# Full mix products of the first block ahead of the shift, with the shift as a later correction of two rows

### What does this kernel compute?

```python
mod_x = (silu(c) @ w_ada + b_ada)[:, None, :]          # six vectors of 2048
sh1, sc1, ga1, sh2, sc2, ga2 = jnp.split(mod_x, 6, axis=-1)
hx = rmsnorm(x, g_norm_mix) * (1 + sc1) + sh1           # x: 512 tokens x 2048
hg = hx.reshape(1, 512, 4, 512)                         # 4 groups of 512 channels
f  = jnp.fft.fftn(hg, axes=(1, 3), norm='ortho').real   # over tokens and channels
x  = x + ga1 * (f.reshape(1, 512, 2048) @ fno_w_out)
h  = rmsnorm(x, g_norm_ffn) * (1 + sc2) + sh2
x  = x + ga2 * (square(relu(h @ w_ffn_in)) @ w_ffn_out) # 2048 -> 8192 -> 2048
return rmsnorm(x, g_final)
```

### What was edited?

The products of the first four units (one block of 512 columns) no longer wait for the shift. They are taken with `fe` as it is without the shift, and what the shift and the Nyquist term add to the two rows concerned is kept in `w_rows` and enters by `row_part`, now 16 rows for each of the two signs, and by `row_end`, now four products. `row_part` of the first four units is done after all four units' products. The first two mix loads stand further ahead in the queue, there are six mix buffers in place of four (the two new ones are taken once, for units 4 and 5, from the spare buffers of the `w_ada` units), and VectorE makes the sums of a unit two units ahead of the products in its loop. The small product that sums the shift by groups takes sums made by VectorE first. The lists that deal out the other units, the combinations and the updates are set anew.

```diff
@@ -54,6 +54,7 @@
     PICK = FIRSTS + 4
     BLOCK = 4
     SHARE = 4
+    SUMS_LEAD = 2
 
     SHIFT1, SCALE1, GATE1, SHIFT2, SCALE2, GATE2 = range(6)
     units = [("seq",)] + [("ada", SCALE1, k) for k in range(DT)]
@@ -67,15 +68,17 @@
     shift2 = [("shift2", b, q) for b in range(D // S_COLS) for q in range(DT // S_ROWS)]
     others = [("ada", j, k) for j in (GATE1, SCALE2) for k in range(DT)]
     others[-LATE:-LATE] = shift2[:early_shift2]
-    between = [3, 2, 3, 3, 3, 2] + [2] * 6 + [3] * 3 + [LATE]
+    between = [1, 3, 3, 3, 3, 3] + [3, 3, 2, 3, 3, 2, 3, 2] + [0, LATE]
     assert sum(between) == len(others)
-    runs, mix_after = [], []
-    for i, w in enumerate(mix_units):
+    runs, mix_after = [], [len(units) - 2 * SHIFT_LAST, len(units) - SHIFT_LAST]
+    for i in range(len(mix_units)):
         runs.append(others[:between[i]])
         others = others[between[i]:]
 
-        mix_after.append(len(units) - SHIFT_LAST * (i == 0))
-        units += [("up", 0), ("up", 1)] * (i == len(mix_units) - 1) + runs[-1]
+        if i + SUMS_LEAD < len(mix_units):
+            mix_after.append(len(units))
+        units += runs[-1]
+    units += [("up", 0), ("up", 1)]
     up_units = [("up", q) for q in range(DT // UK)]
 
     half_units = lambda j: [("up", 2 * j), ("left", j), ("right", j), ("up", 2 * j + 1)]
@@ -110,9 +113,9 @@
     U0 = MU + UPS
     LAST = U0 + PERIODS * PS
     GATE1_AT = 6
-    COMBINE0 = 5
-    UPDATED = [7, 9, 13]
-    AHEAD = UPDATED[-1] + 1
+    COMBINED = [4, 8, 12]
+    UPDATED = [6, 9, 13]
+    SPARE_MIX = (MIX_SLOTS, MIX_SLOTS + 1)
     pe_order = [("ada", SCALE1, k) for k in range(DT) if k % SHARE == SHARE - 1]
     pe_order += [("ada", SHIFT1, k) for k in range(DT) if k not in SHIFT1_BY_DVE]
     pe_order += [("ada", SCALE2, k) for k in range(DT - LATE, DT)]
...
@@ -227,12 +245,13 @@
         xnorm = place("xnorm", [P, 2, TT, COLS], F32, at_hid, skip=UNIT)
         rows_late = place("rows_late", [P, COLS], F32, at_hid, skip=TT * P)
         row_parts = place("row_parts", [P, HALF], F32, at_hid, skip=2 * COLS)
-        w_two = place("w_two", [P, F_TILES, 32], F32, at_hid, skip=2 * COLS + HALF)
+        w_rows = place("w_rows", [P, F_TILES, 32], F32, at_hid, skip=2 * COLS + HALF)
         w_first = place("w_first", [FIRSTS, P], F32, at_hid, skip=3 * COLS)
 
         wsp = place("wsp", [P, WS, 2, UK, COLS], F32R, at_w)
         mixw = [place(f"mixw{i}", [P, UK, COLS], F32, at, skip=skip) for i, (at, skip) in
-                enumerate(((at_w, 2 * UNIT), (at_w, 3 * UNIT), (at_hid, UNIT), (at_hid, 2 * UNIT)))]
+                enumerate(((at_w, 2 * UNIT), (at_w, 3 * UNIT), (at_hid, UNIT), (at_hid, 2 * UNIT),
+                           (at_acts, DT * N), (at_acts, DT * N + UNIT)))]
         stp = place("stp", [P, SLOTS, 2, 2, COLS], F32R, at_w)
         xsp = place("xsp", [P, 2, 2, TT, GD], F32R, at_w)
...
@@ -427,11 +453,15 @@
                     sp.wait_ge(spec_sum, DT)
                 elif n < MIX_SLOTS:
                     sp.wait_ge(chan_sum, F_TILES)
+                elif n in SPARE_MIX:
+                    sp.wait_ge(modp_lo, DT)
+                    sp.wait_ge(nyquist_ready, 1)
                 else:
-                    sp.wait_ge(w_used, n - MIX_SLOTS + 1)
-                sp.dma_start(mixw[n % MIX_SLOTS][:, :, :],
+                    before = max(m for m in range(n) if mix_slot(m) == mix_slot(n))
+                    sp.wait_ge(w_used, before + 1)
+                sp.dma_start(mixw[mix_slot(n)][:, :, :],
                              mix_v[:, UK * q:UK * (q + 1), COLS * d:COLS * (d + 1)])\
-                    .then_inc(mix_full[n % MIX_SLOTS], 16)
+                    .then_inc(mix_full[mix_slot(n)], 16)
 
             for u, w in enumerate(units):
...
@@ -625,8 +655,11 @@
 
             def row_copy(d):
 
-                act.wait_ge(row_sum, d + 1)
-                nc.scalar.activation(row_parts[:, :], banks[:, 4 * ((d + 1) % 2), 0:HALF], ACT.Copy).then_inc(row_out, 1)
+                if d == 0:
+                    act.wait_ge(w_used, GROUPS)
+                else:
+                    act.wait_ge(row_sum, d)
+                nc.scalar.activation(row_parts[:, :], banks[:, row_bank(d), 0:HALF], ACT.Copy).then_inc(row_out, 1)
 
             row_copy(0)
             even_copy(0)
...
@@ -959,11 +992,14 @@
                 for i, vector in enumerate((mods[:, SHIFT1, :], nyquist[:, :])):
                     nc.vector.tensor_copy(shift32[:, :, 16 * i:16 * (i + 1)],
                                           vector.unsqueeze(2).to_broadcast([P, DT, 16])).then_inc(shift_ready, 1)
+                for i, vector in enumerate((mods[:, SHIFT1, :], nyquist[:, :])):
+                    nc.vector.tensor_reduce(group_sums[:, i, :], vector.rearrange("p (g d) -> p g d", g=GROUPS),
+                                            mybir.AxisListType.X, ALU.add).then_inc(shift_ready, 1)
 
             def mix_sums(n):
 
-                tile = mixw[n % MIX_SLOTS]
-                dve.wait_ge(mix_full[n % MIX_SLOTS], 16 * (n // MIX_SLOTS + 1))
+                tile = mixw[mix_slot(n)]
+                dve.wait_ge(mix_full[mix_slot(n)], mix_loads(n))
                 nc.vector.tensor_tensor(tile[:, 2:4, :], tile[:, 0:2, :], tile[:, 2:4, :],
                                         ALU.subtract).then_inc(w_sum, 1)
                 dve.wait_ge(w_sum, n + 1)
...
@@ -994,21 +1030,25 @@
                     .then_inc(token_step, 1)
                 first = banks[0:FIRSTS, 4, :]
                 nc.vector.tensor_tensor(two_first[:, 0:1], f0[:, 0:1], first[:, 0:1], ALU.add).then_inc(token_step, 1)
-                nc.vector.tensor_scalar(two_first[:, 1:2], first[:, 16:17], 0.5, None, ALU.mult).then_inc(token_step, 1)
+                nc.vector.tensor_scalar(two_first[:, 1:2], first[:, 1:2], 0.5, None, ALU.mult).then_inc(token_step, 1)
                 dve.wait_ge(token_step, 5)
-                for e0, half_nyq, mean_of in ((shifted, nyq, fe[:, :, 0]),
-                                              (two_first[:, 0:1], two_first[:, 1:2], f0[:, 0:1])):
-                    nc.vector.scalar_tensor_tensor(mean_of, e0, 0.5, half_nyq, ALU.mult, ALU.add)\
-                        .then_inc(token_step, 1)
+                nc.vector.scalar_tensor_tensor(token_gap[:, :], shifted, -0.5, nyq, ALU.mult, ALU.add)\
+                    .then_inc(token_step, 1)
+                nc.vector.scalar_tensor_tensor(f0[:, 0:1], two_first[:, 0:1], 0.5, two_first[:, 1:2],
+                                               ALU.mult, ALU.add).then_inc(token_step, 1)
                 nc.vector.scalar_tensor_tensor(w_first[:, 0:1], two_first[:, 0:1], -0.5, two_first[:, 1:2],
                                                ALU.mult, ALU.add).then_inc(token_step, 1)
-                by_column = lambda tile: tile.unsqueeze(2).to_broadcast([P, F_TILES, 32])
-                nc.vector.scalar_tensor_tensor(w_two[:, :, :], by_column(shifted), -0.5, by_column(nyq),
-                                               ALU.mult, ALU.add).then_inc(token_step, 1)
+                dve.wait_ge(token_step, 6)
+                columns = by_group(token_gap[:, :]).unsqueeze(3).to_broadcast([P, GROUPS, 2, 16])
+                rows_of_tokens = w_rows[:, :, :].rearrange("p (g b) r -> p g b r", g=GROUPS)
+                nc.vector.tensor_tensor(rows_of_tokens[:, :, :, 0:16], columns,
+                                        sums[:, :, 0:2, 0].unsqueeze(3).to_broadcast([P, GROUPS, 2, 16]),
+                                        ALU.add).then_inc(token_step, 1)
+                nc.vector.tensor_copy(rows_of_tokens[:, :, :, 16:32], columns).then_inc(token_step, 1)
 
             def combine(d):
 
-                dve.wait_ge(w_used, (DT // UK) * (d + 1))
+                dve.wait_ge(block_done, d + 1)
                 b = 4 * (d % 2)
                 dve.wait_ge(even_out, d + 1)
                 nc.vector.tensor_tensor(gated[:, 2:4, :], gated[:, 0:2, :], banks[:, b + 2:b + 4, :],
@@ -1085,28 +1125,22 @@
                     else:
                         gemv(w[1], w[2])
 
-            for n in range(MU):
-                if 1 <= n < AHEAD:
-                    mix_sums(n)
+            for n in range(MU - 1):
                 if n == 0:
-                    run_gemvs(0, 0, 2)
+                    run_gemvs(0)
+                    shift_vector()
+                if n + SUMS_LEAD < MU:
+                    mix_sums(n + SUMS_LEAD)
+                if n == 1:
+                    run_gemvs(1, 0, 2)
                     shift_token()
-                    run_gemvs(0, 2)
-                elif n < AHEAD:
+                    run_gemvs(1, 2)
+                elif n >= 2:
                     run_gemvs(n)
-                if n == AHEAD - 1:
-                    for later in range(AHEAD, MU - 1):
-                        mix_sums(later)
-                        run_gemvs(later)
-                if n == COMBINE0:
-                    combine(0)
+                if n in COMBINED:
```

(160 more changed lines are left out.)

7 lines of the change are left out of this document (3 added, 4 removed).

### What did one profiled run look like?

One profiled execution on the slowest core, in us unless ns is written; L12 is line 12 of the kernel. 1 busy time (PEld: TensorE's weight loads), 2 busy tenths in 40 slices (PEclk: granted clock), 3 DMA queues, 4 the chain that ended last, 5 costly groups with the idle time before them and its releaser, 6 DMA issues.

```text
span 1635.7 us, 18429 instructions
## 1 busy us (share of the span) xinstructions
PE 1581.6 (97%) x7025; PEld 1230.4 (75%) x7025; DVE 1270.5 (78%) x1182; ACT 549.3 (34%) x668; POOL 17.8 (1%) x32
## 2 busy tenths in 40 slices
PE   5999989999999999999999999999999999999997
PEld 4663333788888888888888888888888888888875
DVE  6758998868888888877777777777777777777878
ACT  5320112553333333333333333333333333333332
POOL 0000000100000000000000000000000000000000
PEclk9999999999999999999999999999999999999998
DMA  8999997724444444333333333333333333332352
GB/s 336 363 411 412 410 398 280 306 78 154 155 154 155 154 155 154 129 104 103 103 103 103 103 103 103 103 103 103 103 103 102 103 102 104 102 104 102 105 204 103
DMA packets 97035, 272.71 MB, mean 167 GB/s; under 512 B 4388, under 2 KB 5716, under 8 KB 85076
## 3 DMA queue, kind: packets, MB, share of 16 engines
q1 hardware_dynamic: 93664, 249.91, 42.5%
q0 software_dynamic: 3184, 22.14, 3.8%
q10 hardware_dynamic: 144, 0.07, 0.0%
HBM read 263.71 MB, written 8.39 MB: 166 GB/s over the span
## 4 chain that ended last, share of the span: by engine, by line
PE 82%; DVE 12%; DMA 2%; issue 2%; ACT 1%; SPq 0%; DVEq 0%; ACTq 0%
PE banks L1371 16%; PE banks L1372 16%; PE banks L1373 16%; PE banks L1708 11%; PE banks L1712 11%; PE banks L1710 11%; DVE acc_s L869 2%; DVE acc_a L869 2%; DVE acc_b L1070 1%; DVE mixw L967 1%; DMA raw<-in_w_ada 1%; DMA xres<-in_x 1%; DVE stp L1210 1%; PE banks L1389 1%; DMA raw<-in_w_ffn_out 1%
## 5 line engine op out<-in xcount | busy, mean ns | idle before, releaser
L1210 DVE TENSOR_TENSOR stp<-raw,stp 128x1024 fp32r<-128x1024 f32 x330 | 402.1, 1223 | 156.2 <-ACT stp L736 153.7
L736 ACT ACTIVATE stp<-raw 128x1024 fp32r<-128x1024 f32 x330 | 343.1, 1054 | 521.6 <-PE banks L1373 231.3
L1371 PE MATMUL banks<-acts,stp 128*128 128x512 f32 x1024 | 400.4, 391 | 0.2 <-DVE acts L1147 0.2
L1372 PE MATMUL banks<-acts,stp 128*128 128x512 f32 x1024 | 398.9, 390 | 0.0
L1373 PE MATMUL banks<-acts,stp 128*128 128x512 f32 x1024 | 398.9, 390 | 0.0
L1708 PE MATMUL banks<-stp,hid 128*128 128x512 f32 x840 | 326.9, 389 | 0.3 <-DVE stp L1210 0.3
L1712 PE MATMUL banks<-stp,hid 128*128 128x512 f32 x840 | 326.8, 389 | 0.0
L1710 PE MATMUL banks<-stp,hid 128*128 128x512 f32 x840 | 326.8, 389 | 0.0
L1231 DVE TENSOR_TENSOR dacc<-dacc,banks 128x1024 f32<-128x1024 f32 x202 | 245.6, 1216 | 14.3 <-PE banks L1712 14.3
L1371 PEld LDWEIGHTS banks<-acts,stp 128*128 128x128 f32 x1024 | 192.5, 188 | 40.5 <-DVE acts L1147 0.6
L1373 PEld LDWEIGHTS banks<-acts,stp 128*128 128x128 f32 x1024 | 192.5, 188 | 40.2
(11 more groups left out here) (203 smaller groups left out, 1243.0 us busy)
## 6 DMA issues: line engine op xcount, KB each, us to landing
raw<-in_w_ffn_in SPq DMA_DIRECT2D x64, 1024.0 KB, 7.3
raw<-in_w_ffn_out SPq DMA_DIRECT2D x64, 1024.0 KB, 5.1
raw<-in_w_ada SPq DMA_DIRECT2D x52, 1024.0 KB, 8.5
spare<-in_w_ada SPq DMA_DIRECT2D x28, 1024.0 KB, 12.7
mixw<-in_w_mix SPq DMA_DIRECT2D x16, 1024.0 KB, 15.2
gate_w<-in_w_ada POOLq DMA_DIRECT2D x16, 1024.0 KB, 5.3
xres<-in_x SPq DMA_DIRECT2D x4, 1024.0 KB, 11.7
xmix_d<-xres POOLq DMA_DIRECT2D x4, 1024.0 KB, 11.5
```

The source lines that it names most:

```text
L736: nc.scalar.activation(stp[:, slot, 0, :, :], source.rearrange("p (a n) -> p a n", a=2), ACT.Copy).then_inc(w_hi, 1)
L1210: nc.vector.tensor_tensor(stp[:, slot, 1, :, :], source.rearrange("p (a n) -> p a n", a=2), stp[:, slot, 0, :, :].bitcast(F32), ALU.subtra ...
L1371: nc.tensor.matmul(bank, w_hi_ap, m_hi, start=first, stop=False)
L1372: nc.tensor.matmul(bank, w_hi_ap, m_lo, start=False, stop=False)
```

### What were the times without the change?

| what | value |
|---|---|
| median of three runs | 1641.08 us |
| the profiled execution's own time | 1637.52 us |
| span of the profile | 1635.7 us |
| TensorE busy | 1581.6 us (97%) |
| VectorE busy | 1270.5 us (78%) |
| ScalarE busy | 549.3 us (34%) |
| first feed-forward product (L1371) of the chain | at 296.33 us |
| mean DMA rate over the span | 167 GB/s |

### What did the forecast say?

VectorE and the transfers run nearly without a gap, so only VectorE's holes can be won: 19.0 to about 10 us wins 9, about 1 goes back for added work, giving 1633 us, range 1624 to 1641.

### Faster or slower?

Run time went up by 0.6%.

The changed kernel took 1648.72 us (median of four runs, 1647.04 to 1650.84) against 1640.14 us for the kernel before in the runs beside it. The ratio is 1.006, 95% interval 1.0045 to 1.0074: it is slower by 7 to 12 us (8.6 us between the medians). The span of the profile went from 1635.7 to 1645.3 us, 9.6 us more, and the first feed-forward product starts at 306.46 us instead of 296.33 us, 10.1 us later. From that product to the end both traces take 1339 us, so all of it is lost ahead of the feed-forward part.

The account below looks back on a forecast made before the run.

Parts of the forecast that it names:

- The slack that the forecast saw in the transfers at the end of the mix: From 260 to 280 us transfers stand at 208 GB/s and 0.58 of their time, so they can follow.
- three holes in VectorE's work: Waits for the first mix tile and two turnings of the shift: 19.0 us in all becomes about 10, 9 us won.
- The hole in front of the token operations: VectorE's wait for the shift's second turning: 7.2 us falls to about 2, with four sum operations and two products ahead.
- The hole at the shift vector: VectorE's wait for the first turning: 6.3 us stays roughly 6, as first gate products queue behind the third mix load.
- The hole at the first mix tile: VectorE's wait for the first mix tile: 5.5 us shrinks to about 2, its load being moved ahead.
- The forecast's slower way: Held buffers and later gate loads run the queue dry near 115 us: about 1646 us; slower by over 0.2%: 0.08.

Follow-up runs that it names:

- the fastest kernel tried: Changed kernel with first update one unit later, VectorE's shift operations later, first gate loads ahead, correction rows of units 0 to 2 early: 1630.59 us, 0.9948.
- the kernel where TensorE waited 8.4 us for the shift vector: Against the fastest kernel tried, only unit 0's products stand ahead of the shift's transform, and its rows are turned between unit 1's halves: 1640.08 us, 1.0018.

### Why was the prediction wrong?

The forecast was 1633 us, 8 us faster; the kernel is slower by 7 to 12 us (1.006 times the time before). The main cause is that VectorE, which sets the pace of the mix, waits 29.2 us in place of 19.0 us for other engines and tiles: it is busy for 153.01 us in place of 162.19 us between 100 and 290 us, and the first feed-forward product starts 10.1 us later.

What bounds the kernel there was read rightly: VectorE's holes decide. The bytes and VectorE's work stayed the same, the feed-forward part only shifted, and the fastest kernel tried, which fills more holes (busy 167.57 us in the same stretch), took 0.9948 times the time before. The slack that the forecast saw in the transfers at the end of the mix was there too: in that fastest kernel their busy share is 1.03 from 260 to 280 us, before the change 0.58. Over 100 to 290 us they stand at 1.00 there (399 GB/s, before 0.97 and 378 GB/s), so by this share the order of the work alone can hardly win more in this stretch.

The step that failed is that three holes in VectorE's work would fall from 19.0 to about 10 us. It counted the work that was moved into a hole on VectorE, and took the moment at which the hole ends as fixed. That moment is set by TensorE, whose order the change also rewrote:

- The hole in front of the token operations (which take the shift's transformed rows) was to fall from 7.2 to 2 us, because sums and gate products now lie in front of it. Only the four sums are new there, 4.9 us; two gate products lay there before as well. With a fixed end that gives 2.3 us. It measured 6.4 us, 14 us later: the products of units 0 to 2, 7 us each, stand ahead of the shift's transform and second turning, where only three quarters of unit 0's stood, so the token operations start at 145.43 us in place of 131.46 us. With the second turning put between the halves of unit 2, and three correction rows early, the wait fell to 2.9 us and the kernel to 1.0038 times the time before, from 1.006. With one unit's products ahead in place of three, this wait and that for the first turned rows both fell to 0.6 us, though the kernel still took 1.0046 times the time before.
- The hole at the shift vector (VectorE's first operations on the turned shift) was to stay near 6 us. It became two, 7.7 us for the first gate product and 4.0 us for the turned rows. With the gate loads put ahead again and three products there the kernel took 1.0028 times the time before. In that kernel the first product still waited, 6.9 us for its bias row, so the load's place in the queue, which the forecast named, was not the only cause.
- The hole at the first mix tile was to fall from 5.5 to 2 us. It moved to the second tile and measured 5.3 us there.
- The forecast did not look at the later half of the change, where the first update of x stands one unit earlier. The gate's row sums on TensorE wait for the last gate product on VectorE, which the sums of two more units, the first combination and the longer waits bring from 177.7 to 189.4 us, and unit 6's products stand between the row sums and the last of the gate copy. VectorE waited 5.5 us. With the update put back by one unit alone the kernel took 1.003 times the time before: 5 us of the loss.

The forecast's slower way, at about 1646 us, was transfers that run dry near 115 us because buffers are held. At that place they did not: their share is 1.03 from 100 to 120 us and 1.02 from 120 to 140 us. So that this way's time lies near the measured one is chance. They do pause later, from 145 us on (0.48 of the time from 150 to 155 us). The queue waits first 9.3 us for a buffer that a late gate product of VectorE holds, then 5.6 us, to 154.67 us, for the correction rows that release the first block's mix tiles, and then 8.5 us for those of unit 4, which holds a spare buffer. In the changed kernel VectorE is late anyway, and its trace shows no wait of VectorE for a transfer between 123 and 210 us. Once the shift's waits were taken away it did pay: with VectorE's shift operations put later, 5.5 us of waits for two tiles appeared at 161 and 171 us, and with one unit's products ahead of the shift in place of three, 5.0 us. By their ratios these two kernels won 3.6 and 2.3 us against the changed kernel.

The gains of the three edits (update one unit later, shift operations later, gate loads ahead) add up: alone they bring the first feed-forward product forward by 5.0, 4.7 and 4.3 us, together by 14.3 us, and the kernel to 0.9968 times the time before. With the correction rows early too it took 0.9948 times the time before, 8 us less between the medians, and by its trace the first feed-forward product starts 5.6 us earlier than before the change. So full products ahead of a late correction can be used here, if the sides of the change fit each other. What the moved products themselves bring of this was not tried; with VectorE's order alone, and no product moved, the kernel before gained 3 us (0.9983).

### What carries over to other kernels?

Work put into a wait fills it only if the moment that ends the wait stays where it was: before counting, follow the releaser's own queue through the change. Work moved ahead on an engine with slack still delays whatever stands behind it, and if the engine without slack waits for that, it is on the path; a buffer whose release moves behind the same work makes the loads late as well. When an order is changed on one engine, the others' orders and the points where buffers come free have to be set to it: one edit of TensorE's order made no clear difference on one kernel (1.006 to 1.0046) and cost another, whose VectorE order did not suit it, 11 us (0.9948 to 1.0018).

### What did the runs show of the hardware that was not expected?

TensorE's idle time cost more than itself. In the changed kernel it waited 17.2 us for the last gate product, the granted clock fell to 0.50 (1.2 GHz, the lower level), and the six row-sum products behind the wait took 5.46 us; before the change, with the engine at work and the clock at 1.00, the same six took 2.84 us (timeline of TensorE, before and after):

```profile
180.69 2.84 PE L1439 MATMUL banks<-acc_s,ones 128*128 128x512 f32 x6
189.56 5.46 PE L1473 MATMUL banks<-acc_s,ones 128*128 128x512 f32 x6 [17.24 <-DVE acc_s L902]
```

The mean clock from 195 to 205 us was 1.00 again. By the chain of waits these 2.6 us lie on the way to the gate copy, so they are about half of the 5.5 us for which VectorE waited there; no run took them away by themselves. In the kernel where TensorE waited 8.4 us for the shift vector, the transform behind it took 7.29 us in place of 5.37 us (mean clock 0.73 in place of 1.00).

A wait this long was not needed. Before the change the clock stood at 0.50 from 132 to 138 us, where TensorE had waited 0.6 and 1.3 us behind the products of the shift's transform; four products of unit 0 took 3.78 us there, and four of unit 2 at 1.00 took 1.98 us.
